# Modulation columns ahead of their turns, a single product of ones for the latent mean square, and other stream ranks in the first block of a two-block transformer kernel

## The edit

The latent mean square no longer accumulates on PE: ACT squares, DVE adds the squares into ACC (the first is a copy), and one product of ones over ACC follows, with R worked out right behind (`stats_add` and `stats_end`, lines 474 and 483, which exist before). The context mean square stays as it was, and comes ahead of the columns. Columns 0 and 4, and 3 and 7, are both issued before their turns; column 1 is issued before the first scaled pair and turned after it; the first four-term group comes ahead of columns 2 and 6. In `mod_mm` the wait for the weights now stands behind that for the bank. The counts in `warmth` are all 0, so `keep_warm` issues nothing. In the first block `heads`, `att_turn`, `att_copy` and `keeping` get other ranks.

```diff
-    x_squares = mean_square(XT, [m_x, m_x1], 512)
+    for j in range(8):
+        x_sum = stats_add(XT[:, j, :], ACC[:, :], (m_x, m_x1)[j // 4], j == 0)
+    m_r = stats_end(x_sum, R[:, :], ACC[:, :])
...
+    warmth = {5: 0, 'four': 0, 6: 0}
...
+            r.warm = 0 if a else warmth.get(j, 0)
             emit("mod_mm", r)
...
-    m_r = root_of(x_squares, R[:, :], 512)
-    c_squares = mean_square(XC, [m_xc], 256)
...
-    columns(0, 4, 1)
+    c_squares = mean_square(XC, [m_xc], 256)
+    rows_of[0] = mod_column(0)
+    rows_of[4] = mod_column(4)
+    mod_turn(*rows_of[0])
+    mod_turn(*rows_of[4])
     opens_splits(1)
-    columns(5)
+    rows_of[1] = mod_column(1)
     hx_ready += scaled_pair(0)
-    columns(2, 6)
+    mod_turn(*rows_of[1])
+    rows_of[5] = mod_column(5)
+    mod_turn(*rows_of[5])
     hx_ready += scaled_pair(1)
     four_terms(0)
+    rows_of[2] = mod_column(2)
+    mod_turn(*rows_of[2])
+    rows_of[6] = mod_column(6)
+    mod_turn(*rows_of[6])
+    hx_ready += scaled_pair(2)
     opens_splits(2)
-    columns(3)
-    hx_ready += scaled_pair(2)
+    rows_of[3] = mod_column(3)
     four_terms(1)
-    columns(7)
+    rows_of[7] = mod_column(7)
+    mod_turn(*rows_of[3])
+    mod_turn(*rows_of[7])
+    four_terms(2)
     hx_ready += scaled_pair(3)
-    four_terms(2)
     opens_splits(4)
...
-    ranks = [[opened_delta(), gate_columns(), convs(0), convs(1), heads(), turn_values(), delta_output()],
+    ranks = [[opened_delta(), gate_columns(), convs(0), convs(1), turn_values(), delta_output()],
              [scans(0), scans(1)],
-             [*(chained(a, jobs[a::3]) for a in range(3)), keeping],
+             [heads(), *(chained(a, jobs[a::3]) for a in range(3)), att_turn(), att_copy()],
              [fourier(), att_scores()],
              [projections()],
-             [queries(), att_max(), att_scale(), att_turn(), att_copy()],
-             [f_split(), reopened(), mods, embeddings]]
+             [queries(), att_max(), att_scale()],
+             [f_split(), reopened(), mods, embeddings, keeping]]
...
+        def keep_warm(r):
+            for _ in range(r.warm):
+                pe.matmul(PS[:, r.use.b, :], ones[:, :], XT[:, 0, :], start=True, stop=True)
...
         def mod_mm(r):
             if r.p.c:
                 pe.wait_ge(*r.p.c)
-            pe.wait_ge(*r.p.landed)
             if r.k0 == 0:
                 opened(r.use)
+                keep_warm(r)
+            pe.wait_ge(*r.p.landed)
```

More of the change, by code:

```diff
@@ L55 @@
 class Rec:
-    pass
+    warm = 0
 def flat(t):
@@ L583, in four_terms @@
             r.ends = i == 1 and k % 2 == 1
+            r.warm = warmth["four"] if r.start and not i else 0
             if r.ends:
@@ L594, in scaled_pair @@
                         lambda j: MOD[:, j, 0:1], R[:, :], 512, [m_r])
-    def columns(*js):
-        for j in js:
-            mod_turn(*mod_column(j))
-    columns(0, 4, 1)
+    rows_of = {}
+    c_squares = mean_square(XC, [m_xc], 256)
[3 more added lines that the diff above has]
+    mod_turn(*rows_of[4])
     opens_splits(1)
-    columns(5)
+    rows_of[1] = mod_column(1)
     hx_ready += scaled_pair(0)
-    columns(2, 6)
+    mod_turn(*rows_of[1])
+    rows_of[5] = mod_column(5)
+    mod_turn(*rows_of[5])
     hx_ready += scaled_pair(1)
     four_terms(0)
+    rows_of[2] = mod_column(2)
[3 more added lines that the diff above has]
+    hx_ready += scaled_pair(2)
     opens_splits(2)
-    columns(3)
-    hx_ready += scaled_pair(2)
+    rows_of[3] = mod_column(3)
     four_terms(1)
-    columns(7)
+    rows_of[7] = mod_column(7)
+    mod_turn(*rows_of[3])
+    mod_turn(*rows_of[7])
+    four_terms(2)
     hx_ready += scaled_pair(3)
-    four_terms(2)
     opens_splits(4)
@@ L1859, in mm @@
             b = r.use.b
+            if r.warm:
+                opened(r.use)
+                keep_warm(r)
             rows = slice(r.i * 128, r.i * 128 + 128) if r.ncol >= 128 else slice(0, r.ncol)
```

## The computation

```python
mod = jax.nn.silu(c) @ lp['w_mod'] + lp['b_mod']          # 6 x 1024 values; the same for c_ctx
sh1, sc1, g1, sh2, sc2, g2 = jnp.split(mod[:, None, :], 6, axis=-1)
h = _rms(x, lp['norm1']) * (1 + sc1) + sh1                # latent, 512 tokens
hc = _rms(xc, lp['norm1']) * (1 + csc1) + csh1            # context, 256 tokens
P, Pc = _project(h, lp, rope), _project(hc, lp, None)
```

## The kernel as it stood

| | |
|---|---|
| median of 3 runs | 3204.73 us (3204.52 to 3204.86) |
| the profiled execution, its own time | 3206.67 us |
| its span, first to last instruction | 3204.9 us |
| PE busy, share of the span | 3127.0 us, 98% |
| DVE, ACT, POOL busy | 55%, 35%, 2% |
| mean granted TensorE clock | 0.991 of 2.4 GHz |

### One profiled run, no edit

How to read it: one execution, slowest core, us unless ns; L and a number is a source line. 1 busy time by engine, 2 the same in 40 slices (tenths; PEclk the granted TensorE clock), 3 DMA queues, 4 the chain that set the end, 5 groups by cost and what they waited for, 6 DMA issues and landing times.

```text
span 3204.9 us, 42789 instructions
## 1 busy us (share of the span) xinstructions
PE 3127.0 (98%) x17840; PEld 2480.5 (77%) x17840; DVE 1766.1 (55%) x2404; ACT 1127.2 (35%) x1600; POOL 62.9 (2%) x65
## 2 busy tenths in 40 slices
PE   7999999999999999999999999999999999999997
PEld 5777856788888888766788888788887767888886
DVE  4466664534354344778764344743446777643446
ACT  4432353423232223335443223432233354432233
POOL 0013300000000000000000000000000000000000
PEclk9999999999999999999999999999999999999998
DMA  6110035333332322311232332333232212333232
GB/s 253 40 33 23 30 139 184 106 99 99 95 96 94 101 96 89 98 60 53 89 102 93 99 99 88 123 98 98 93 92 92 75 48 86 99 97 98 95 92 86
DMA packets 83425, 298.49 MB, mean 93 GB/s; under 512 B 9633, under 2 KB 11297, under 8 KB 81313
## 3 DMA queue, kind: packets, MB, share of 16 engines
q1 hardware_dynamic: 83232, 295.75, 28.5%
HBM read 289.42 MB, written 6.29 MB: 92 GB/s over the span
## 4 chain that ended last, share of the span: by engine, by line
PE 92%; DVE 4%; issue 2%; ACT 2%; DMA 0%; SPq 0%; DVEq 0%; ACTq 0%
PE PS L1870 79%; PE PS L1952 3%; PE PS L2203 1%; PE PS L2186 1%; PE PS L1885 1%; PE PS L2205 1%; PE PS L2081 1%; PE PS L2224 1%; PE PS L2213 1%; ACT SPL L2259 1%; PE PS L2145 1%; PE PS L2157 0%; PE PS L2176 0%; PE PS L1905 0%; PE PS L1912 0%
## 5 line engine op out<-in xcount | busy, mean ns | idle before, releaser
L1870 PE MATMUL PS<-HS,SPL 128*128 128x512 f32 (+1 forms) x7752 | 1804.7, 393 | 7.6 <-DVE HS L2606 3.2
L1870 PEld LDWEIGHTS PS<-HS,SPL 128*128 128x128 f32 (+1 forms) x7752 | 1449.2, 188 | 330.9 <-issue 19.7
L2558 DVE TENSOR_TENSOR SPL<-RAW,SPL 128x1024 fp32r<-128x1024 f32 (+1 forms) x483 | 578.6, 1201 | 728.8 <-ACT SPL L2259 724.9
L2259 ACT ACTIVATE SPL<-RAW 128x1024 fp32r<-128x1024 f32 (+1 forms) x483 | 498.2, 1035 | 848.6 <-PE PS L1870 848.1
L1870 PE MATMUL PS<-FF,SPL 128*128 128x512 f32 x2880 | 654.6, 389 | 0.0
L1870 PEld LDWEIGHTS PS<-FF,SPL 128*128 128x128 f32 x2880 | 540.6, 188 | 112.2
L2955 DVE SCALAR_TENSOR_TENSOR CA<-AP__150,CW,CA 128x512 f32<-128x512 f32 x240 | 180.0, 750 | 6.2
L2457 ACT ACTIVATE FF<-TMP 128x512 fp32r<-128x512 f32 x88 | 55.7, 633 | 235.9 <-DVE TMP L2925 235.9
L2451 ACT ACTIVATE SA<-SA 128x512 f32<-128x512 f32 x88 | 55.5, 633 | 191.7 <-DVE SA L2915 191.7
L2915 DVE TENSOR_TENSOR SA<-PS,R 128x512 f32<-128x512 f32 x88 | 60.5, 691 | 98.8 <-PE PS L1870 98.5
L2927 DVE TENSOR_TENSOR FF<-TMP,FF 128x512 fp32r<-128x512 f32 x88 | 60.9, 692 | 66.6 <-ACT FF L2457 66.6
(11 more groups left out here) (295 smaller groups left out, 2227.2 us busy)
## 6 DMA issues: line engine op xcount, KB each, us to landing
RAW<-in_w_ff_in SPq DMA_DIRECT2D x176, 512.0 KB, 3.7
RAW<-in_w_in SPq DMA_DIRECT2D x88, 512.0 KB, 3.7
RAW<-in_w_ff_out SPq DMA_DIRECT2D x80, 512.0 KB, 3.6
RAW<-in_w_ff SPq DMA_DIRECT2D x64, 512.0 KB, 3.7
MW<-in_w_mod SPq DMA_DIRECT2D x32, 512.0 KB, 4.1
RAW<-in_w_out SPq DMA_DIRECT2D x24, 512.0 KB, 4.4
MW<-in_w_mod SPq DMA_DIRECT2D x8, 1024.0 KB, 19.5
RAW<-in_w_ple_gate SPq DMA_DIRECT2D x16, 512.0 KB, 4.1
```

Source lines behind the costliest of these rows:

```text
L1870: m = pe.matmul(o, w[x][:, r.kp + k, rows], r.T[:, r.k0 + k, y, 0:r.cols], start=r.start and k == 0 and (x, y) == (0, 0), stop=r.stop and ...
L2259: a.activation(SPL[:, s, 0, 0:n], RAW[:, s, 0:n], AF.Copy).then_inc(w_hi, 1)
L2558: v.tensor_tensor(SPL[:, s, 1, 0:n], RAW[:, s, 0:n], SPL[:, s, 0, 0:n], ALU.subtract).then_inc(w_lo, 1)
```

## Measured

New time over old: 0.9978, so close to no change.

The changed kernel takes 3198.37 us, the median of 14 runs (3196.60 to 3201.33), beside 3205.38 us (3200.64 to 3208.35) for 14 runs of the kernel before on the same chip. The ratio is 0.9978, with a 95% interval of 0.9971 to 0.9986: 7.0 us less, between 4.5 and 9.3. The profiled execution took 3197.52 us, with a span of 3195.7 us and a mean granted clock of 0.993 (3204.9 and 0.991 before). Lines of engine code stand 19 or 20 higher than before: L1885 is L1905, L1870 is L1889.

The account below looks back on a forecast made before the run. The first block was taken as bound by PE's product work, with 25 us of idle time and lost clock as the ranks' ceiling. Gains 0 + 6 + 3 = 9 us gave 3195.7 us by the median; range 3183 to 3206.

Parts of the forecast that it names:

- Part A: Head: one product for the latent mean square; shorter chain offset by slow context products, worth 0.
- The chain to the context group: Head: squares, adds, one product, then root; context products begin at 17.2 us.
- The slow pitch: Context group on PE: products at 0.43 us instead of 0.235, for six of eight pairs.
- the losing end of 2.4: Head: if PE stays slow through the context group and columns 0 and 4, 2.4 us of loss.
- Part B: Modulation columns: new order avoids the clock fall (4.1 us) and waits (about 2.2); third four-term group 6.3 earlier, called 6.
- granted 1.00 from 30 to 45: Sign for the column stretch: granted clock stays full from 30 to 45 us; a fall near 34 would disprove it.
- rival 2: Head: slow pitch through the columns, or clock falling at column 5's copy wait; time 3202 us; chance 0.10.
- Part C: First block: new ranks remove about half of PE's 6.84 us idle time in the last hundred, 3 us of gain.
- Rival 4: Inverses on POOL: late head norms stall one by 16.8 us; 10.8 us slower overall, 3215.5; chance 0.08.
- Rival 1: First block: ranks worth nothing or giving back up to 4 us, front as worked out; 3198.7 to 3203; chance 0.22.

Follow-up runs that it names:

- e1: Kernel before with only the latent squares added on DVE and one product of ones; column order and ranks as before: 3204.13 us, ratio 0.9997.
- e4: Changed kernel with the ranks of the kernel before, keeping the latent sum and new column order: 3198.80 us, 0.9981 of before.
- e7: Changed kernel with the old ranks, except that transposing and copying of attention rows rises from 5 to 2: 3202.13 us, 0.9992 of before.
- e8: Changed kernel with the old ranks, except that the head norms fall to the inverses' rank: 3206.91 us, 1.0008 of before.
- e9: Changed kernel with only the storing of embeddings back at its old rank; head norms and attention rows keep their new ranks: 3197.11 us, 0.9979 of before.
- e2: Kernel before with only the new order of columns, turns, pairs and four-term groups; mean square and ranks as before: 3197.76 us, ratio 0.9977.
- e5: Kernel before with the new column order and new ranks, keeping the eight products of ones over latent squares: 3196.59 us, ratio 0.9976.
- e6: Changed kernel plus six unread products of ones on PE while it waits for the latent sum: 3194.60 us, 0.9971 of before.
- e3: Kernel before with only the four changed ranks; mean square and column order as before: 3199.73 us, ratio 0.9983.
- e10: Changed kernel with the old ranks, plus six unread products on PE ahead of the latent sum: 3198.13 us, 0.9983 of before.
- e11: Changed kernel plus six unread products ahead of the latent sum and five more before turns of columns 1, 5, 2, 6: 3194.60 us, 0.9971 of before.

## Review

### Why the prediction was right or wrong

The direction and most of the size came out: 7.0 us less where 9 was forecast, 3198.37 where 3195.7 was. Of its classes, "faster", below 3198.3, had 0.60: the median lies just above that line, and the interval of the ratio reaches to both sides of it, so only that the time fell is shown. The steps did less well than the sum.

**Part A, worth 0.** The total agrees (e1: 0.9997), but two of its terms were off, with opposite signs. The chain to the context group was 1.25 us longer than worked out (18.45, forecast 17.2): the first square was through at 8.41 instead of 8.05, the adds ended at 14.42 instead of 13.6, and the product of ones took 2.05 instead of 1.72. The slow pitch was forecast for six of eight pairs, 6.1 us for the group; it took 5.14 here and 5.3 to 6.5 in e1, e4, e7, e8 and e9. So the first column, forecast at 23.3, is at 23.52 here, which is luck, and 23.4 to 24.6 in those. The step that failed is "worth 0" as a description of the head: A costs 1.0 to 1.3 us at the first column (e1 and before, e4 and e2, after and e5), about half of the losing end of 2.4; the columns behind it were not slow (1.93 us for two). One execution scatters as much, 22.51 to 23.80 in the four profiles without A, and the last two pairs hold the moved wait of `mod_mm` too, which no run tests alone; the length of the context group does not overlap, 3.76 us in those four and 5.14 to 6.47 in the six with A and no early products. The Trainium skill's rule, cited ahead (page "TensorE: Matmul & The Clock Gate", section "What's actually happening": the throttled state is the default, and activity releases it), points this way, and e6 bears it out: six products that nothing reads bring the group back to 3.76 us. A further cost was in no step: the wait of 0.57 to 0.62 us after the first 24 products of the stretch of 72, for the context root's scaling, is in the profiles of all nine kernels with A and in none of before, e2, e3 and e5. That scaling empties the bank of the context squares, so this is read as a wait for that bank; no run tests it. With the clock up in both up to there, A takes the gates from 60.91 (e2) to 63.03 (e4), 2.1 us later.

**Part B, worth 6.** It carries the result: alone 0.9977, 7.4 us, and the gates 7.3 us earlier, so the working (6.3 and a round 6) was a little short. That the old order loses clock is borne out: in its three profiles the level was down for about 10 (before), 7 (e1) and 17 us (e3). The step that failed is that the new order loses none: "granted 1.00 from 30 to 45" held in the profiles of e2, e4, e5 and e9 and failed in those of the change, e6, e7, e8 and e10. In the change it cost 1.6 us (4.58 less 2.97). This is the second half of rival 2, a fall of the level about the wait for the copy of column 5, at 1.6 us of the 4.1 I gave it, since the fall is 3.5 us long; it comes at 31.5, just behind that wait. The third group began at 46.10, forecast 45.15; that is 0.95 late, less than the 1.6 of the fall, as the first four-term group began at 31.18 and not at 31.75, mostly because the wait for the copy of column 5 was 1.03 us and not 1.4. The gates began at 63.74, forecast "near 62". It did not all last, either: the slow products at 75.78, after the small products of the gates' turn, take 1.90 us instead of 1.10 in e2, and from the gates to the first Fourier product it is 35.3 us in the change and 33.7 before. These 1.6 us were in no step. Part B is not shown to cause them: the level falls there in all profiles but those of before, e2 and e11, also in e1 and e3, which have the old order.

**Part C, worth 3.** The size is unsettled: by ratios of pairs that differ in the ranks, 5.5 (before and e3), 0.3 (e2 and e5), 1 (e4 and after) and 3.8 us (e10 and e6), each uncertain by about 3. By the profiles, from the gates to the MLP, 4.6, 0.9, 2.2 and 3.5 us. Both lists have a mean near 2.7. The table says it with all profiles that have the old ranks or all the new ones, five each: 502.5 to 505.7 us from the gates with the old, 501.1 to 502.4 with the new, means 504.1 and 501.6. But the step that gave the 3 failed: half of the idle 6.84 us between 400 and 500 was to go, and there it rose to 7.68; idle time fell between 200 and 400, from 9.23 to 5.30 us. So the size agrees by luck. A part of it may be clock: the mean over the weave's stretch is 1.00 in e3, e5, e6 and the change and 0.99 in before, e2, e4 and e10; but it is 1.00 in e1, with the old ranks, and 0.99 in e11, with the new. Why B and C don't add up stays open.

**Rival 4, late head norms.** Its mechanism came, its effect not. The wait on POOL is 13.0 us where 16.8 was worked out, and the first scaling is 8.4 us later in spite of an earlier front. That the end doesn't move is due to attention's move of rank: with the norms' rank alone (e8) the kernel is 8.7 us above e4 and back at the time of before, with both (e9) it is not. So the chance of 0.08 was given to the right place, and what saved it was a part of the change that I had costed by itself. What in attention takes up the time was only seen, not tested by itself: by 350 us 18 of the 64 score products are done in the change and 4 in e4.

**Rival 1** (ranks worth nothing, 3198.7 to 3203) and the forecast lie within the same interval of the measurement; the change's own pair (e4 and after, 1 us) is closer to rival 1, the mean of the four pairs to the forecast.

**The sum, by stages of the profiles.** The span is 9.2 us shorter, as forecast: 4.5 up to the gates' projection (forecast 6), 1.6 lost again from there to the first Fourier product (forecast nothing), 3.9 gained in the weave up to the output projection and 1.0 from there to the MLP (forecast 3 for both), 1.5 in the untouched rest (forecast nothing). So errors of both signs cancel, and that the span agrees is in part luck. The median moved by 7.0 and not by 9 since the profiled execution of before lay 1.3 us above its 14 runs' median, and that of the change 0.9 below.

### What to carry to other kernels

Products that look redundant on PE may be what keeps it fast for the next group; before they are taken out, look at the pitch of what follows them, and if it must be kept, a few unread products in PE's wait did it here (e6). A rank change that loses 8.7 us alone (e8) can be harmless with a second one (e9), so a set of ranks is tested as a set, and its members one by one before any is credited. Where a step fills a wait, the wait behind it is the next place to look at: here the copy of column 5, which stood 1.0 us in PE's way in e2 and in the change.

### What the runs showed of the hardware

Executions of one kernel differ by up to 11 us (before: 3200.14 to 3211.56), and the difference goes with the granted clock. Of the 80 runs of the kernel before, 2 had a mean clock of 0.989 and 3211.4 us on average, 21 had 0.990 and 3205.9 us, 30 had 0.991 and 3205.5, 18 had 0.992 and 3203.0, and 9 had 0.993 and 3201.2. Over all 205 runs, each taken against its own kernel's mean, the slope is about -1.8 us for each 0.001, and the standard deviation falls from 2.13 to 1.20 us once it is taken out. The change's runs average 0.9926 and those of before 0.9911, so by this slope an estimated 2.7 of its 7 us go with the clock; e2 averages 0.9932.

The fall itself doesn't follow from the order of the work alone. e2 and the change have the same products and waits from 28 to 31 us (0.50 and about 1.04 us), yet one kept 2.4 GHz and the other fell. What differs ahead of it, the pitch of the context group, doesn't decide either: e6 had the fast group and fell, e4 and e9 the slow one and held. Nor does one long wait: in e1 the level held through the wait of 1.82 us that ended at 35.97 and fell near 37.5, in e3 it fell near 27.9 behind waits of 0.5 us. What settles it in an execution stays open. With the waits filled (e11) the clock held from 25 to 100 us, in the one profile taken; it did so in e2's, too.
